# Position bias of the prompt scores: added on VectorE from fp32, or accumulated in PSUM by TensorE from two bf16 tables

### What does this kernel compute?

```python
scale = HEAD_DIM ** -0.5
logits = jnp.einsum('...qkgd,...jkd->...kgqj', q, k).astype(jnp.float32) * scale + bias
logits = jnp.where(valid, logits, -1e30)
sink = sinks.astype(jnp.float32).reshape(N_KV_HEADS, GROUP)[:, :, None, None]
m = jnp.maximum(jnp.max(logits, axis=-1, keepdims=True), sink)
p = jnp.exp(logits - m)
probs = p / (jnp.sum(p, axis=-1, keepdims=True) + jnp.exp(sink - m))
return jnp.einsum('...kgqj,...jkd->...qkgd', probs.astype(v.dtype), v)
```

### What does the change do?

TensorE lays the bias into the two score banks before the scores: an identity matmul of 512 columns for the upper bf16 part and one for the rest, per bank. VectorE takes the maximum of two heads in one reduction from PSUM, then makes the negated maximum with the sink in one more small operation. ScalarE takes the exponentials from PSUM, all four behind that small operation, and the score banks come free once ScalarE is done. The four score matmuls go bank by bank, where they had alternated between the banks and the halves of the array. The bias table, one fp32 copy before, becomes eight bf16 copies and eight subtractions. Signs turn, since scores are no longer negated.

```diff
-        e.tensor_copy(biasP, T1[:, :, ::-1]).then_inc(tab_v, 1)
+        t1 = T1.rearrange("p (m i a) k -> p m a i k", m=4, i=2)
+        for m in range(4):
+            hi = bHi[:, 2 * m:2 * m + 2, :].rearrange("p a (i k) -> p a i k", i=2)
+            lo = bLo[:, 2 * m:2 * m + 2, :].rearrange("p a (i k) -> p a i k", i=2)
+            for a_ in range(2):
+                e.tensor_copy(hi[:, a_], t1[:, m, a_, :, ::-1]).then_inc(b_hi, 1)
+                e.wait_ge(b_hi, 2 * m + a_ + 1)
+                i = e.tensor_tensor(lo[:, a_], t1[:, m, a_, :, ::-1], hi[:, a_], ALU.subtract)
+        i.then_inc(tab_v, 1)
...
-                for k, s_ in enumerate(HEADS):
-                    h = 4 * m + s_
-                    if k % 2 == 0:
-                        e.wait_ge(at_qk, 2 * t + k // 2 + 1)
-                    e.tensor_tensor_reduce(out=s2[:, s_, :], in0=ps[(t % 2) * 2 + s_ % 2][:, (s_ // 2) * 256:(s_ // 2 + 1) * 256],
-                                           in1=biasP[:, h, :], scale=1.0, scalar=nsinkP[:, h:h + 1], op0=ALU.add, op1=ALU.min,
-                                           accum_out=st[:, s_:s_ + 1]).then_inc(at_mx, 1)
+                for half in range(2):
+                    e.wait_ge(at_qk, 2 * t + half + 1)
+                    e.tensor_reduce(st[:, half:4:2], ps[(t % 2) * 2 + half].rearrange("p (i k) -> p i k", i=2), AX.X,
+                                    ALU.max).then_inc(at_mx, 1)
                 e.wait_ge(at_mx, mx_before(t + 1))
-                e.tensor_tensor(st[:, 4:8], st[:, 0:4], sinkP[:, 4 * m:4 * m + 4], ALU.add).then_inc(at_ea, 1)
+                e.scalar_tensor_tensor(st[:, 8:12], st[:, 0:4], -1.0, nsinkP[:, 4 * m:4 * m + 4], ALU.mult, ALU.min).then_inc(at_nm, 1)
+                e.wait_ge(at_nm, prompt(t + 1))
+                e.tensor_tensor(st[:, 4:8], st[:, 8:12], sinkP[:, 4 * m:4 * m + 4], ALU.add).then_inc(at_ea, 1)
...
-                for k, s_ in enumerate(HEADS):
-                    e.wait_ge(at_mx, mx_before(t) + k + 1)
-                    x = e.activation(pb_[:, 256 * s_:256 * s_ + 256], s2[:, s_, :], AF.Exp, bias=st[:, s_:s_ + 1], scale=-1.0)
+                e.wait_ge(at_nm, prompt(t + 1))
+                for s_ in range(4):
+                    x = e.activation(pb_[:, 256 * s_:256 * s_ + 256], ps[(t % 2) * 2 + s_ % 2][:, (s_ // 2) * 256:(s_ // 2 + 1) * 256],
+                                     AF.Exp, bias=st[:, 8 + s_:9 + s_])
...
             if t >= 2:
-                e.wait_ge(at_mx, mx_before(t - 1))
+                e.wait_ge(at_ex, t - 1)
...
-            for k, s_ in enumerate(HEADS):
-                c, half = 2 * m + s_ // 2, s_ % 2
-                hp, cb = slice(half * 64, half * 64 + 64), (s_ // 2) * 256
-                bank, lh = ps[(t % 2) * 2 + half], MTA[half * 64:half * 64 + 64, qb, c, :]
-                if qb >= 1:
-                    x = e.matmul(bank[:, cb:cb + 256], lh, KT[hp, qo - 128:qo + 128], start=True, stop=True)
+            for half in range(2):
+                hp, bank = slice(half * 64, half * 64 + 64), ps[(t % 2) * 2 + half]
+                e.matmul(bank, ident_b, bHi[:, 2 * m + half, :], start=True, stop=False)
+                e.matmul(bank, ident_b, bLo[:, 2 * m + half, :], start=False, stop=False)
+                for i in range(2):
+                    cb, lh = i * 256, MTA[hp, qb, 2 * m + i, :]
+                    if qb >= 1:
+                        x = e.matmul(bank[:, cb:cb + 256], lh, KT[hp, qo - 128:qo + 128], start=False, stop=i == 1)
```

More of the change, by code:

```diff
@@ L113, in build_program @@
     T1 = sb("T1", 22736, [16, 256])
-    biasP = sb("biasP", 27344, [16, 256])
+    bHi = sb("bHi", 27344, [8, 512], BF16)
+    bLo = sb("bLo", 29392, [8, 512], BF16)
     KcT = sb("KcT", 31440, [16, 128], BF16)
@@ L216, in build_program @@
                                                              sem("gm_rg"), sem("gm_gn"), sem("gm_tr"), sem("gm_cp"))
-    qs_v = sem("qs_v")
-    at_qk, at_mx, at_ea, at_ex, at_es, at_nr = (sem("at_qk"), sem("at_mx"), sem("at_ea"), sem("at_ex"), sem("at_es"),
+    qs_v, b_hi = sem("qs_v"), sem("b_hi")
+    at_qk, at_mx, at_nm, at_ea, at_ex, at_es, at_nr = (sem("at_qk"), sem("at_mx"), sem("at_nm"), sem("at_ea"), sem("at_ex"), sem("at_es"),
                                                 sem("at_nr"))
@@ L252, in build_program @@
     NS = len(SLOTS)
-    HEADS = (0, 2, 1, 3)
     ADA_SLOT = {2 + 5 * i_ // 2: 29 + i_ for i_ in range(13)}
     def mx_before(t):
-        return 2 * min(t, 4) + 4 * max(0, t - 4)
+        return 2 * t
     def prompt(t):
@@ L529, in dve @@
         e.tensor_scalar(nsinkS, sinkS, -1.0, None, ALU.mult).then_inc(tab_v, 1)
-        e.tensor_scalar(mrow[0:1, :], ones_b[0:1, :], blk0[0:1, 0:1], -1.0, ALU.mult, ALU.mult).then_inc(tab_v, 1)
-        e.memset(a_sb[0:16, :], -NEG).then_inc(tab_v, 1)
+        e.tensor_scalar(mrow[0:1, :], ones_b[0:1, :], blk0[0:1, 0:1], None, ALU.mult).then_inc(tab_v, 1)
+        e.memset(a_sb[0:16, :], NEG).then_inc(tab_v, 1)
         e.wait_ge(tab_mm, 1)
         e.wait_ge(tab_v, 4)
-        e.tensor_scalar(a_sb[0:16, 127:255], ps[3][0:16, 0:128], -1.0, None, ALU.mult).then_inc(tab_v, 1)
+        e.tensor_copy(a_sb[0:16, 127:255], ps[3][0:16, 0:128]).then_inc(tab_v, 1)
         e.wait_ge(ld_T1, 256)
-        e.tensor_copy(biasP, T1[:, :, ::-1]).then_inc(tab_v, 1)
+        t1 = T1.rearrange("p (m i a) k -> p m a i k", m=4, i=2)
[7 more added lines that the diff above has]
+        i.then_inc(tab_v, 1)
         e.wait_ge(ld_S1, 256)
-        e.tensor_copy(biasS1[0:32, :, 0:128], S1[0:32, :, ::-1]).then_inc(tab_v, 1)
-        e.tensor_copy(biasS1[0:32, :, 128:132], S1n[0:32, :, ::-1]).then_inc(tab_v, 1)
+        e.tensor_scalar(biasS1[0:32, :, 0:128], S1[0:32, :, ::-1], -1.0, None, ALU.mult).then_inc(tab_v, 1)
+        e.tensor_scalar(biasS1[0:32, :, 128:132], S1n[0:32, :, ::-1], -1.0, None, ALU.mult).then_inc(tab_v, 1)
         for w in range(4):
@@ L675, in dve @@
         e.wait_ge(in_ev, NIN)
-        e.tensor_copy(QS.rearrange("p b (c t) -> p b c t", c=8),
-                      MTA[:, 8, :, 0:TS].rearrange("p c (b t) -> p b c t", t=4)).then_inc(qs_v, 1)
+        e.tensor_scalar(QS.rearrange("p b (c t) -> p b c t", c=8),
+                        MTA[:, 8, :, 0:TS].rearrange("p c (b t) -> p b c t", t=4), -1.0, None, ALU.mult).then_inc(qs_v, 1)
         e.wait_ge(ld_bS, 64)
@@ L870, in act @@
                     e.activation(MTA[:, o // 128:o // 128 + 4, idx, :], bank.rearrange("p (t c) -> p t c", t=4), AF.Identity,
-                                 scale=-0.125).then_inc(in_ev, 1)
+                                 scale=0.125).then_inc(in_ev, 1)
                 else:
-                    e.activation(MTA[:, 8, idx, 0:TS], bank[:, 0:TS], AF.Identity, scale=-0.125).then_inc(in_ev, 1)
+                    e.activation(MTA[:, 8, idx, 0:TS], bank[:, 0:TS], AF.Identity, scale=0.125).then_inc(in_ev, 1)
             else:
@@ L1122, in scores @@
             qo = qb * 128
-            for k, s_ in enumerate(HEADS):
-                c, half = 2 * m + s_ // 2, s_ % 2
-                hp, cb = slice(half * 64, half * 64 + 64), (s_ // 2) * 256
-                bank, lh = ps[(t % 2) * 2 + half], MTA[half * 64:half * 64 + 64, qb, c, :]
-                if qb >= 1:
-                    x = e.matmul(bank[:, cb:cb + 256], lh, KT[hp, qo - 128:qo + 128], start=True, stop=True)
[L1129 to L1134, removed]
+            for half in range(2):
[6 more added lines that the diff above has]
+                        x = e.matmul(bank[:, cb:cb + 256], lh, KT[hp, qo - 128:qo + 128], start=False, stop=i == 1)
+                    else:
+                        e.matmul(bank[:, cb:cb + 128], lh, KT[hp, TM:TT], start=False, stop=False)
+                        e.matmul(bank[:, cb:cb + 128], ones_b[0:1, :], mrow[0:1, :], start=False, stop=False)
+                        x = e.matmul(bank[:, cb + 128:cb + 256], lh, KT[hp, 0:128], start=False, stop=i == 1)
+                x.then_inc(at_qk, 1)
         def probs_transpose(t):
```

### What did one profiled run look like?

The page is one execution under the profiler, slowest core; times in us unless marked ns, Lnnn a source line. Parts: engine busy times, 40 slices in busy tenths (PEclk is TensorE's granted clock), DMA queues, the critical chain, the costliest instruction groups (busy, mean ns, idle before and its releaser), DMA issues.

```text
span 1828.1 us, 30062 instructions; the slowest of 8 cores (1814.0 to 1828.1 us)
## 1 busy us (share of the span) xinstructions
PE 1473.3 (81%) x11348; PEld 813.5 (44%) x11348; DVE 603.7 (33%) x1475; ACT 423.7 (23%) x865; POOL 152.2 (8%) x196
## 2 busy tenths in 40 slices
PE   0311779897866899218999999999999999999993
PEld 0111668654544444004444444444444444444452
DVE  0043004434698100772210133142232332423354
ACT  0532103234466223352123100101101001010032
POOL 0001003200000000000000000000000000000025
PEclk9955889999555899558999999999999999999996
DMA  9599866857575444914544545445445454444139
GB/s 210 156 165 165 143 101 106 138 104 130 97 116 94 121 70 70 259 80 65 95 72 70 93 70 90 73 70 94 72 74 98 76 96 70 70 70 70 24 49 147
DMA packets 90492, 184.36 MB, mean 101 GB/s; under 512 B 6080, under 2 KB 12976, under 8 KB 90352
## 3 DMA queue, kind: packets, MB, share of 16 engines
q0 software_dynamic: 77488, 149.43, 51.1%
q1 hardware_dynamic: 10560, 24.09, 4.4%
q10 hardware_dynamic: 2304, 8.91, 1.2%
HBM read 304.54 MB, written 18.31 MB: 177 GB/s over the span
## 4 chain that ended last, share of the span: by engine, by line
PE 70%; DVE 9%; DMA 7%; issue 5%; SPq 4%; ACT 2%; POOL 1%; DVEq 0%; POOLq 0%; ACTq 0%
PE ps L1267 26%; PE ps L1278 26%; PE ps L1230 7%; PE ps L1088 5%; DMA ring<-wada_u 4%; PE ps L1095 3%; DVE S L625 2%; SPq L327 2%; DMA cT<-cT 1%; DVE rtm L707 1%; DVE tmpb L726 1%; DVE OT L710 1%; DMA S1n<-a_scr 1%; PE ps L1017 1%; ACT sqx L813 1%
## 5 line engine op out<-in xcount | busy, mean ns | idle before, releaser
L1267 PE MATMUL ps<-H2T,fring 128*128 128x512 bf16 (+1 forms) x3072 | 475.6, 318 | 36.8 <-ACT H2T L965 36.8
L1278 PE MATMUL ps<-HID,fring 128*128 128x512 bf16 (+3 forms) x3072 | 483.6, 319 | 0.0
L1267 PEld LDWEIGHTS ps<-H2T,fring 128*128 128x128 bf16 x3072 | 231.3, 98 | 280.8 <-issue 40.5
L1278 PEld LDWEIGHTS ps<-HID,fring 128*128 128x128 bf16 x3072 | 240.1, 99 | 236.3 <-issue 1.2
L753 DVE TENSOR_TENSOR ACC<-ps,ACC 128x512 f32<-128x512 f32 (+2 forms) x336 | 170.7, 532 | 242.2 <-PE ps L1278 242.2
L974 ACT ACTIVATE rl<-ps 128x512 f32<-128x512 f32 (+1 forms) x192 | 84.0, 471 | 690.8 <-PE ps L1267 690.4
L742 DVE TENSOR_TENSOR HID<-rl 128x512 bf16<-128x512 f32 (+1 forms) x192 | 97.2, 534 | 385.0 <-ACT rl L974 385.0
L1088 PE MATMUL ps<-ring,HT 128*128 128x256 bf16 (+1 forms) x1152 | 132.5, 278 | 2.7 <-DVE a_sb L534 2.7
L1088 PEld LDWEIGHTS ps<-ring,HT 128*128 128x128 bf16 (+1 forms) x1152 | 115.0, 101 | 18.6 <-issue 5.1
L430 POOL DMA_DIRECT2D fring<-wff_u x64 | 47.4, 741 | 899.4 <-PE ps L1267 366.0
L1017 PE MATMUL ps<-siluT,ring 128*128 128x17 bf16 x1344 | 41.5, 174 | 84.5 <-DMA ring<-wada_u 68.9
(11 more groups left out here) (173 smaller groups left out, 993.6 us busy)
## 6 DMA issues: line engine op xcount, KB each, us to landing
fring<-wff_u POOLq DMA_DIRECT2D x64, 1024.0 KB, 8.6
ring<-wada_u POOLq DMA_DIRECT2D x42, 1024.0 KB, 14.9
ring<-win_u POOLq DMA_DIRECT2D x13, 1024.0 KB, 10.7
XT<-xT SPq DMA_DIRECT2D x16, 608.0 KB, 31.6
xc<-xT SPq DMA_DIRECT2D x16, 544.0 KB, 12.2
yT<-OT ACTq DMA_DIRECT2D x16, 544.0 KB, 11.6
ring<-wout_u POOLq DMA_DIRECT2D x8, 1024.0 KB, 8.7
fring<-wada_u POOLq DMA_DIRECT2D x6, 1024.0 KB, 8.7
```

Of the source, the lines that this page charges most:

```text
L1267: i = e.matmul(ps[FBANK[(1, G)]][:, 0:n], w[:, kc, j % 2, :], H2T[:, kc, o:o + n], start=kc == 0, stop=kc == 15)
L1278: i = e.matmul(ps[FBANK[(2, G)]][:, 0:n], w[:, k8, (m % 4) * 128:(m % 4 + 1) * 128], HID[:, (g * 8 + k8) % 16, o:o + n], start=k8 == 0, st ...
```

### What were the times without the change?

| what | value |
|---|---|
| time, median of 3 runs | 1828.84 us (1827.26 to 1834.97) |
| profiled execution: its own time, span of the slowest core | 1829.67 us, 1828.1 us |
| spans of the eight cores | 1814.0 to 1828.1 us |
| PE, DVE, ACT busy, whole span | 81%, 33%, 23% |
| stretch 480 to 590 us: PE, DVE, ACT busy | 74.21, 97.79, 66.65 us of 110.00 |
| stretch 480 to 590 us: granted TensorE clock | 0.52 |
| stretch 600 to 604, 608 to 612, 612 to 616 us: granted clock | 0.50, 0.89, 1.00 |
| stretch 462 to 480 us: PE busy, granted clock | 18.00 of 18.00 us, 0.50 |
| first VectorE score operation of three slots in turn | 519.72, 523.29, 526.75 us |
| first and last VectorE score operation of the prompt | 461.7, 590.5 us |

### What happened to the run time?

The kernel now needs 0.87% more time.

| | before | after |
|---|---|---|
| time, median | 1828.84 us | 1846.53 us |
| fastest run | 1826.08 us | 1844.18 us |
| ratio, 95% interval | | 1.0087 [1.0053, 1.0121] |
| profiled execution: its own time, span | 1829.67, 1828.1 us | 1844.81, 1842.9 us |
| spans of the eight cores | 1814.0 to 1828.1 us | 1827.9 to 1842.9 us |

The changed kernel is slower by 0.87%, about 16 us. Two of its five runs, and one of the kernel before, were disturbed on one half of the chip; the medians hold them, the ratio doesn't.

A forecast was written before the change was run, and what follows sets the result against it. The prediction took VectorE to set the pace of the prompt slots, with TensorE slower if its clock stayed at 1.2 GHz. TensorE's +9 us and the tables' +3 us summed to +12 us: 1840 us, range 1822 to 1857.

The forecast's parts named there:

- VectorE sets the pace of the slots: Prompt slots before the change: VectorE busy 97.79 of 110 us over 28 slots, 3.9 us a slot, ScalarE and TensorE waiting.
- TensorE's new work costs 25 us if the clock stays at 1.2 GHz, nothing if it rises, so take a third, 9 us: Prompt slots: at 1.2 GHz TensorE needs 4.8 us a slot against 4.0, about +25 us over 32 slots; +9 us taken.
- The scores lose the overlap of the two halves of the array, 0.3 us a slot: Score matmuls of the prompt slots on TensorE: 0.6 us a slot becomes about 0.9 without the overlap.
- VectorE saves 0.1 to 0.2 us a slot, 3 to 6 us in all: Prompt slots: four score operations and a small one, 1.97 us, give way to two reductions and two small operations, about 1.8.
- The tables cost 3 us: Bias table preparation: eight copies near 0.3 us and eight subtractions near 0.6 sit ahead of the eviction TensorE needs, +3 us.

### Why was the prediction right?

The forecast was 1840 us, slower by 12 us; the change measured 1.0087 [1.0053, 1.0121], 16 us. The direction and the size hold, though the parts lay elsewhere than forecast.

The main cause: sixteen identity matmuls of 512 columns in the four slots of the first prompt block (block 0), where TensorE runs at 1.2 GHz and is already the limit. Without them in those slots alone, the changed kernel went from 1.0087 to 1.0042 and the attention from 164.4 to 155.6 us; put into the kernel before, in those slots alone, they lengthened its attention from 154.1 to 161.5 us. In every slot of the kernel before they made 163.5 us and 1.0059 [1.0044, 1.0075]. The second cause is the preparation of the two tables: with its subtractions moved behind the eviction that TensorE waits for, besides, the ratio fell from 1.0042 to 1.0016 [1.0006, 1.0027].

Point by point:

- "VectorE sets the pace of the slots." Right for the later blocks, wrong for block 0. The stretch from 480 to 590 us, which the forecast read, begins when block 0 is nearly over; from 462 to 480 us TensorE was busy 18.00 of 18.00 us at a clock of 0.50, and that number was in the table of before. VectorE waited 7.1 us for it over the four slots. It was the place where each new matmul would cost its full length.
- "TensorE's new work costs 25 us if the clock stays at 1.2 GHz, nothing if it rises, so take a third, 9 us." The term came out at 9.4 us (154.1 to 163.5 us, the matmuls alone added to the kernel before), but not as a third of a loss spread over the stage. Block 0's matmuls make 7.4 us of it and those of all later blocks 2.0, most of this in the first slot of the next block, which still runs at 1.2 GHz. The clock of the later blocks rose from 0.52 to 0.92 in the changed kernel and to 0.94 with the matmuls alone, so for most of the stage and not for "part" of it. That the size agrees is in part luck.
- "The scores lose the overlap of the two halves of the array, 0.3 us a slot." The price was right where TensorE is the limit, 0.33 us a slot and 1.3 us in block 0, and the reason was wrong, in the description of the change and in the forecast: the order of heads before, 0, 2, 1, 3, already went bank by bank, and the change keeps it. It is the two identity matmuls between the banks' scores that part the last score matmul of one half from the first of the other, which had started together. With all four ahead of the scores, block 0's first three slots took 23.3 us, and 24.3 in the changed kernel.
- "VectorE saves 0.1 to 0.2 us a slot, 3 to 6 us in all." The size of a slot's work was right: from the first reduction to the end of the second small operation it took 1.81 us (510.19 to 512.00), 1.97 before. The gain in all was smaller. Over the third to the seventh block the slots came every 3.87 us in the mean, 3.91 before, and from the first transposition of a finished block on, the changed kernel took 100.3 us, 101.5 before and 102.0 in the kernel before with the same TensorE work: 1.2 to 1.7 us won.
- The wait that the forecast left out: all four exponentials stand behind both maxima. At the end of block 0 TensorE waits for ScalarE, and this wait grew from 1.40 to 2.48 us, 1.1 us on every core, with the identity matmuls of block 0 or without them.
- "The tables cost 3 us." They cost 3 to 5. The copies took 0.43 us each where 0.3 was set, and a pair 1.13 us; 4.45 us from the first table operation to the small sample table became 9.1. From the first table operation to the start of the attention it was 214.6 us before and 218.0 after, 3.4 more, and 4.4 lay between two kernels that differ in the subtractions alone (219.2 and 214.8 us). In time these two were at 1.0042 and 1.0016, 0.26%, near 5 us. The attention started 5.1 us later in all; the other 1.8 us are the table load, which landed later in the changed kernel (232.5 us, 230.7 before), but with the same preparation at 228.2 us in another run. That looks like chance; no run shows its cause.

The accounts close: 9.4 us for the matmuls, 0.9 for the rest of the attention (1.3 for their place between the scores and 1.1 for the wait, less the 1.7 that VectorE won, and 0.2 open), 3.4 for the tables and 1.8 for the later landing, some 15.4 us of about 16.

That the reduction would bring so little was in a row: 686 ns for 512 elements from SBUF, against a fused operation on 256 that started every 0.40 us. The Trainium skill, VectorE: DVE Perf Modes, in its section on the perf-mode tier table, says that `tensor_reduce` has only a 1x program. This trace agrees: two in a row took 1.28 us for 1,024 fp32 elements a partition, 0.8 a ns, where the fp32 copy of the table moved 4,096 in 2.29 us, 1.8 a ns.

### What carries over to other kernels?

Work moved to an engine that idles "on average" is charged where that engine is full: read the first units of a stage apart from the later ones, here 18.00 busy of 18.00 us in front of a window with a third idle. Table preparation that doubles in length belongs behind any small operation that another engine waits for, if the same engine has idle time just after. A faster TensorE clock pays nothing where VectorE sets the pace. And before a later start is charged to a change, count it from the load that it waits for: here a third of 5.1 us was the load.

### What did the runs show of the hardware?

- Four matmuls of 512 columns a slot of some 3.5 us, added to a stage where TensorE was busy 57.17 of 86 us at a clock of 0.52, raised the clock to 0.94 (kernel before with the extra matmuls), though the engine had idle time left: 61.70 of 86 us busy. The Trainium skill, TensorE: Matmul & The Clock Gate, in its section on what is actually happening, says that the slow level is the default and that activity releases it; these two runs agree, 0.52 against 0.94 with nothing else changed.
- A TensorE that the profile calls full doesn't have to be at the fast level: 18.00 of 18.00 us busy at 0.50, with score matmuls of 128 columns and sample matmuls of 32. No run shows what kept it there: in the changed kernel the same stretch has the identity matmuls of 512 columns as well, and stays at 0.50 (17.77 of 18.00 us busy). So the busy share of the profile doesn't tell the level.
- Two score matmuls that use different halves of the array (64 rows each) started at the same time, 472.56 us. With two identity matmuls over all 128 rows between them, a slot took 0.33 us longer.
- ScalarE's exponential of 256 elements took 474 ns in the mean out of PSUM and 500 ns out of SBUF, four in a row 1.57 and 1.72 us.
